# Early first projections, key rotations between them, and the convolution norm as a factor of output rows, in a hybrid decoder layer

**Profiler page.** The page is one execution under the profiler, slowest core; times in us unless marked ns, Lnnn a source line. Parts: engine busy times, 40 slices in busy tenths (PEclk is TensorE's granted clock), DMA queues, the critical chain, the costliest instruction groups (busy, mean ns, idle before and its releaser), DMA issues.

```text
span 1381.3 us, 16778 instructions
## 1 busy us (share of the span) xinstructions
PE 1328.4 (96%) x6385; PEld 1111.3 (80%) x6385; DVE 672.6 (49%) x1188; ACT 421.3 (31%) x733; POOL 544.0 (39%) x395
## 2 busy tenths in 40 slices
PE   7979999999998898999999999999999999999996
PEld 6956888888878897877888888888888888888885
DVE  3299999999969787258212212120303030302126
ACT  4357222231358788113311111202111111111115
POOL 2240555739998331027242323314132232322226
PEclk9989999999999999999999999999999999999998
DMA  5231112220111121212210101010120202010003
GB/s 192 54 85 31 47 47 54 61 59 3 31 35 43 28 81 73 97 46 91 92 62 31 61 31 61 30 61 32 59 71 20 91 2 89 30 61 30 30 0 122
DMA packets 67536, 76.81 MB, mean 56 GB/s; under 512 B 3460, under 2 KB 54936, under 8 KB 67480
## 3 DMA queue, kind: packets, MB, share of 16 engines
q1 hardware_dynamic: 67480, 76.08, 17.9%
HBM read 64.53 MB, written 4.19 MB: 50 GB/s over the span
## 4 chain that ended last, share of the span: by engine, by line
PE 86%; DVE 7%; POOL 2%; DMA 2%; ACT 1%; issue 1%; SPq 0%; POOLq 0%; DVEq 0%; ACTq 0%
PE banks L481 25%; PE banks L482 25%; PE banks L483 25%; PE banks L674 2%; PE banks L725 2%; POOL y L1428 1%; DVE scores L1507 1%; PE banks L695 1%; PE banks L696 1%; PE banks L639 1%; DMA xs<-in_x 1%; DMA gu_raw<-in_w_gate_up 1%; DVE qi_lo L1482 1%; DVE y L1750 1%; PE banks L640 1%
## 5 line engine op out<-in xcount | busy, mean ns | idle before, releaser
L481 PE MATMUL banks<-act_hi,gu_hi 128*128 128x512 f32 x704 | 274.2, 389 | 0.0
L483 PE MATMUL banks<-act_hi,gu_lo 128*128 128x512 f32 x704 | 273.9, 389 | 0.0
L482 PE MATMUL banks<-act_lo,gu_hi 128*128 128x512 f32 x704 | 273.9, 389 | 0.0
L1785 DVE TENSOR_TENSOR h_f<-banks,silu 128x512 f32<-128x512 f32 x40 | 27.7, 692 | 408.5 <-ACT silu L1098 408.5
L1374 POOL TENSOR_TENSOR h_lo<-h_f,h_hi 128x1024 fp32r<-128x1024 f32 x21 | 50.5, 2405 | 343.7 <-ACT h_hi L1102 331.9
L1523 DVE TENSOR_SCALAR_CACHE_REDUCE mask<-scores,small 128x384 bf16<-128x384 f32 (+1 forms) x186 | 163.7, 942 | 1.1
L1790 DVE TENSOR_TENSOR y<-banks,y 128x1024 f32<-128x1024 f32 x80 | 98.0, 1225 | 118.7 <-PE banks L483 118.7
L1369 POOL TENSOR_TENSOR gu_lo<-gu_raw,gu_hi 128x1024 fp32r<-128x1024 f32 x44 | 105.5, 2419 | 124.1 <-ACT gu_hi L1090 124.1
L483 PEld LDWEIGHTS banks<-act_hi,gu_lo 128*128 128x128 f32 x704 | 132.1, 188 | 27.4
L482 PEld LDWEIGHTS banks<-act_lo,gu_hi 128*128 128x128 f32 x704 | 132.1, 188 | 27.4
L481 PEld LDWEIGHTS banks<-act_hi,gu_hi 128*128 128x128 f32 x704 | 132.1, 188 | 27.4
(11 more groups left out here) (230 smaller groups left out, 2464.6 us busy)
## 6 DMA issues: line engine op xcount, KB each, us to landing
gu_raw<-in_w_gate_up SPq DMA_DIRECT2D x22, 1024.0 KB, 7.3
wd_raw<-in_w_down SPq DMA_DIRECT2D x11, 1024.0 KB, 4.9
w_raw<-in_w_in SPq DMA_DIRECT2D x32, 192.0 KB, 2.7
w_raw<-in_w_in SPq DMA_DIRECT2D x24, 256.0 KB, 2.9
xs<-in_x SPq DMA_DIRECT2D x8, 512.0 KB, 7.2
wo_raw<-in_w_out SPq DMA_DIRECT2D x16, 256.0 KB, 5.1
x_res<-in_x SPq DMA_DIRECT2D x16, 256.0 KB, 2.6
out<-y SPq DMA_DIRECT2D x8, 512.0 KB, 2.6
```

The lines of the kernel that those rows point to most:

```text
L481: pe.matmul(dst, a[0], b[0], start=first, stop=False)
L482: pe.matmul(dst, a[0], b[1], start=False, stop=False)
L483: return pe.matmul(dst, a[1], b[0], start=False, stop=last)
L1785: dve.tensor_tensor(h_f[:, j, cols_], ps[:, 2 * half + 1, :], silu[:, cols_], ALU.mult).then_inc(h_done, 1)
```

**Timings so far.**

| | before |
|---|---|
| time, median of 3 runs | 1381.45 us (1378.33 to 1385.29) |
| the profiled execution: time, span | 1383.35 us, 1381.3 us |
| busy: PE | 1328.4 us (96%) |
| busy: DVE | 672.6 us (49%) |
| busy: ACT | 421.3 us (31%) |
| busy: POOL | 544.0 us (39%) |
| chain that ended last: PE, DVE, POOL, DMA | 86%, 7%, 2%, 2% |

**Task.**

```python
proj = x @ w_in[layer]
q, k, v, qi, ki, wi, gate_b, gate_c, h = _split_cols(proj, IN_SPLIT_SIZES)
# q, k, qi, ki each get _apply_rope(.., cos, sin)
attn_out = _dsa_attention(q, k, v, qi, ki, wi)
conv_out = _short_conv(h, gate_b, gate_c, conv_w[layer])   # gate_b * causal conv of gate_c * h, 3 taps
g = mix_norm_g[layer]
mixed = concatenate([_rms_norm(attn_out, g[:512]), _rms_norm(conv_out, g[512:])])
x = _layer_norm(DEEPNORM_ALPHA * x + mixed @ w_out[layer], ln1_g[layer], ln1_b[layer])
# inside _dsa_attention: score = sum over heads of wi * relu(qi . ki), then top 256 keys per query
# _rms_norm: x * rsqrt(mean(x * x) + eps) * g
```

**Change tried.** Three things are rearranged.

First, the opening. The transposes of x blocks 2 to 7 are put between the matmuls of group 0, two blocks in each pair of token blocks, and eight weight slots instead of four are loaded among the x blocks; ScalarE and VectorE split x blocks and weights in the same order. VectorE rotates the keys and the four query heads that group 0 makes as soon as each block is out; the other four heads follow after group 1 (blocks 6 and 7 on GpSimd). The transposes of index blocks 0 to 3 go into the middle of pairs of group 1.

Second, the convolution's norm. GpSimd adds the four squared channel tiles, and TensorE sums the one tile left with a single column of ones, so that one number per token comes out. The convolution goes unscaled into the output projection. Its gains are put into the output weights; the attention rows are multiplied by the reciprocal of the convolution's norm factor, and the output rows by that factor (over alpha) as the residual is added, with the layer norm's epsilon divided by alpha squared.

Third, GpSimd rotates q blocks 0 to 3 ahead of six of the eight key weight slots, and q blocks 4 and 5 ahead of the k blocks.

```diff
-        half_neg = cols(20, 1)
+        half_neg = cols(336, NB)
+        conv_ms = cols(344, NB)
+        conv_root_neg = cols(352, NB)
+        conv_scale = cols(360, NB)
+        conv_inv = cols(368, NB)
...
+        ENTRY_WEIGHTS = {0: (0, 1), 1: (2, 3), 2: (4, 5), 3: (6, 7)}
...
             for b in range(NB):
                 sp.dma_start(xs[:, b, :], x_rows[b]).then_inc(x_loaded[b], 16)
-                if b < 4:
-                    load_w(b)
-            sp.dma_start(cosb[:], rope[0]).then_inc(const_loaded, 16)
...
+                for s in ENTRY_WEIGHTS.get(b, ()):
+                    load_w(s)
+                if b == 4:
+                    load_constants()
...
-            for s in range(4, NSLOT):
+            for s in range(KT, NSLOT):
...
             pe.wait_ge(ident_made, 1)
-            for n in range(2 * NB):
-                b, half = divmod(n, 2)
-                pe.wait_ge(x_loaded[b], 16)
-                if n >= 4:
-                    pe.wait_ge(xt_lo, n - 3)
-                for j in range(4):
-                    k = 4 * half + j
-                    t = pe.transpose(X_BANK[n % 4][:, j * P:(j + 1) * P], xs[:, b, k * P:(k + 1) * P], ident[:])
-                t.then_inc(xt_ready, 1)
...
-            def sum_squares(t):
-
-                pe.wait_ge(squared, t + 1)
-                if t == 0:
-                    pe.wait_ge(const_made, 1)
-                    pe.wait_ge(idx_lo, NB)
+
+            def turn_x(b):
+
                 for half in range(2):
-                    mm = pe.matmul(ps[:, 4 + half, :], ones, square[:, t % 2, half * 512:(half + 1) * 512],
-                                   start=(t == 0), stop=(t == CT - 1))
+                    n = 2 * b + half
+                    pe.wait_ge(x_loaded[b], 16)
+                    if n >= 4:
+                        pe.wait_ge(xt_lo, n - 3)
+                    for j in range(4):
+                        k = 4 * half + j
+                        t = pe.transpose(X_BANK[n % 4][:, j * P:(j + 1) * P], xs[:, b, k * P:(k + 1) * P], ident[:])
+                    t.then_inc(xt_ready, 1)
+
...
+            turn_x(0)
+            turn_x(1)
+
+            def sum_squares():
+
+                pe.wait_ge(square_added, CT - 1)
+                pe.wait_ge(const_made, 1)
+                pe.wait_ge(idx_lo, NB)
+                for b in range(NB):
+                    mm = pe.matmul(ps[:, 4, b:b + 1], square[:, 0, b * P:(b + 1) * P], ones[:, 0:1], start=True,
+                                   stop=True)
                 mm.then_inc(summed, 1)
...
+                pe.wait_ge(key_rotated, b + 1)
                 if b in POOL_BLOCKS:
                     pe.wait_ge(idx_rotated2, b - POOL_BLOCKS[0] + 1)
-                else:
-                    pe.wait_ge(idx_rotated, b + 1)
+                elif b in SEL:
+                    pe.wait_ge(idx_rotated, b - SEL[0] + 1)
...
                         continue
-                    if g == 1 and pair[1] == outs[-1]:
-                        for b in range(3):
-                            turn_idx(b)
                     for m in pair:
                         if m >= 4:
                             pe.wait_ge(proj_out, m - 3)
                         if m == IDX_TILES + 2:
                             pe.wait_ge(relu_ready, len(unit_idx))
-                    if g == 0:
-                        pe.wait_ge(xt_lo, 2 * tiles[pair[1]][2] + 2)
                     for k in range(KT):
+                        if g == 0 and k == 0:
+                            pe.wait_ge(xt_lo, 2 * tiles[pair[1]][2] + 1)
+                        elif g == 0 and k == KT // 2:
+                            pe.wait_ge(xt_lo, 2 * tiles[pair[1]][2] + 2)
+                        if g == 0 and k in (4, 6) and pair[1] != outs[-1]:
+                            turn_x(tiles[pair[1]][2] + k // 2 - 1)
+                        if g == 0 and k == 4 and pair[1] == outs[-1]:
+                            turn_parameters()
+                        if g == 1 and k == 4:
+                            for b in {outs[2]: range(3), outs[4]: (3,)}.get(pair[0], ()):
+                                turn_idx(b)
                         w = (g * KT + k) % 10
                         if m == outs[1]:
...
                                 mm.then_inc(w_used, 1)
-                    if between is not None and pair[0] == outs[2]:
-                        sum_squares(between)
+                    if kind == "k" and pair[0] == outs[2]:
+                        sum_squares()
...
                 project(g)
-                if g >= 3:
-                    sum_squares(g - 3)
-            project(2 + CT, between=CT - 1)
+            project(2 + CT)
...
-            splits(10)
+            x_high(0)
+            splits(2)
+            x_high(1)
+            splits(6)
+            x_high(2)
+            splits(KT)
+            x_high(3)
             def square_of(t):
                 act.wait_ge(conv_done, t + 1)
                 if t >= 2:
-                    act.wait_ge(summed, t - 1)
-                act.activation(square[:, t % 2, :], conv[:, t, :], ACT.Square).then_inc(squared, 1)
+                    act.wait_ge(square_added, t - 1)
+                act.activation(square[:, min(t, 1), :], conv[:, t, :], ACT.Square).then_inc(squared, 1)
...
-                if m == IDX_TILES - 2:
+                if m == NB + 2:
                     for b in range(3):
                         idx_high(b)
+                if m == NB + 4:
+                    idx_high(3)
                 if m in last_pairs:
-                    splits((last_pairs[m] + 1) * KT + 10)
+                    if m < NB:
+                        splits(10)
+                        copy_parameters()
+                    splits(18 if m < NB else 22)
                 copy_out(m)
-            idx_high(3)
+                if m < NB - 4 and m % 2 == 1:
+                    x_high(m + 3)
+                    x_high(m + 4)
             for b in SEL:
                 for h in range(HEADS):
                     relu_of((b - SEL[0]) * HEADS + h)
+                    if b == SEL[0] and h >= 4:
+                        splits(19 + h)
                 if b + 2 < NB:
                     idx_high(b + 2)
...
                     square_of(CT - 1)
-                if m == Q_TILE0 + 5:
-
-                    act.wait_ge(summed, CT)
-                    act.activation(conv_r[:], wide[:, 2048:3072], ACT.Sqrt, scale=1.0 / AW, bias=eps_col
-                                   ).then_inc(conv_root, 1)
+                if m == Q_TILE0 + NB + 5:
+
+                    act.wait_ge(summed, 1)
+                    act.activation(conv_ms, ps[:, 4, 0:NB], ACT.Copy, scale=1.0 / AW).then_inc(conv_mean, 1)
...
-                scale = chan[:, 12 + k:13 + k] if k < CT else 1.0
-                act.activation(wo_hi[half][:, k, :], wo_raw[:, k, :], ACT.Copy, scale=scale).then_inc(wo_high, 1)
+                act.activation(wo_hi[half][:, k, :], wo_raw[:, k, :], ACT.Copy, scale=chan[:, 12 + k:13 + k]
+                               ).then_inc(wo_high, 1)
             act.wait_ge(s_ready, NU)
...
+            def add_square(t):
+
+                pool.wait_ge(squared, t + 1)
+                pool.tensor_tensor(square[:, 0, :], square[:, 0, :], square[:, 1, :], ALU.add).then_inc(square_added, 1)
+                pool.wait_ge(square_added, t)
...
-                nh = HEADS + 1
+                nh = HEADS // 2
...
-                raw = idx_raw[:, b, :]
-                src, u, v = halves(raw[:, 0:576]), halves(rope_u2[:, 0:576]), halves(rope_v2[:, 0:576])
+                n = nh * HD
+                src, u, v = halves(idx_raw[:, b, 0:n]), halves(rope_u2[:, 0:n]), halves(rope_v2[:, 0:n])
                 pool.wait_ge(proj_out, NB + b - SEL[0] + 1)
-                pool.tensor_scalar(wi[:, b * HEADS:(b + 1) * HEADS], raw[:, 576:584], HEADS ** -0.5, 1.0, ALU.mult,
-                                   ALU.mult)
                 pool.tensor_tensor(u, src, cos, ALU.mult)
...
+                pool.tensor_tensor(src[:, :, 1, :], u[:, :, 1, :], v[:, :, 1, :], ALU.add).then_inc(idx_rotated2, 1)
+                pool.wait_ge(idx_rotated2, b - POOL_BLOCKS[0] + 1)
...
             for c in range(CT):
                 convolve(c, range((3 + c) * KT, (4 + c) * KT))
-            for s in range((3 + CT) * KT, (4 + CT) * KT):
+                if c >= 2:
+                    add_square(c - 1)
+            for s in range((3 + CT) * KT, (3 + CT) * KT + 2):
                 split_low(s)
+            add_square(CT - 1)
...
+            def root_conv():
+
+                pool.wait_ge(conv_mean, 1)
+                link(pool.tensor_scalar(conv_ms, conv_ms, EPS, 1.0, ALU.add, ALU.mult))
+                link(root(conv_root_neg, conv_ms))
+                pool.tensor_tensor(conv_inv, conv_ms, conv_root_neg, ALU.mult)
+                pool.tensor_scalar(conv_scale, conv_root_neg, 1.0 / ALPHA, 1.0, ALU.mult, ALU.mult
+                                   ).then_inc(conv_rooted, 1)
...
```

(182 more changed lines are left out.)

**Estimate beforehand.** The prediction took TensorE to bound the kernel except in the first 140 us, where x transfers, the first projection, then VectorE do. Savings of 2 + 8 + 4 = 14 us off 1381 gave 1367 us, range 1355 to 1376.

**Outcome.** New time over old: 0.9896, so faster.

| | before | after |
|---|---|---|
| median, timed beside each other, 5 runs each | 1384.47 us (1378.33 to 1385.29) | 1370.31 us (1369.84 to 1371.35) |
| ratio, 95% interval | | 0.9896 (0.9863 to 0.9928) |
| profiled execution: time, span | 1383.35 us, 1381.3 us | 1371.35 us, 1369.5 us |

What follows compares the result with a forecast made beforehand.

Steps and rivals of the forecast that it cites:

- 2 + 8 + 4: Predicted savings in us: 2 for the opening, 8 for the index stage, 4 for the convolution's norm; 14 off 1381.
- the opening and the index stage pass on what they gain: TensorE is nine tenths busy or more from 140 to 380 us, so early gains or losses move the end almost fully.
- An opening worth 1 to 3 us: Starting the first projection in TensorE's 8.2 us idle hole nets 1 to 3 us, despite moved transposes and four more weight splits.
- The feared waits: In the first projection, the first pair of tiles waits at every weight and block loads queue behind splits.
- An index term of 8 us: Index stage, bound by VectorE: rotating nine heads costs about 5 us a block; earlier and split rotations save 8 us.
- The first score 8 to 10 us earlier, the stage's end 7 to 9: Index stage: first score operation, at 79.81 us before, comes 8 to 10 us earlier; the stage ends 7 to 9 earlier.
- A norm term of 4 us: Convolution's norm: sixteen square-summing passes of 592 ns shrink to one column, saving TensorE 4 us; lost VectorE work counts nothing directly.
- Query rotations ahead of the key weights, no price: Query rotations move into time in which GpSimd waits for key weights; no gain or loss was counted.
- The strongest way to be slower: Weight waits, queued loads and a low clock end the first projection about 9 us later: 1390 us; slower had chance 0.05.

**Why the prediction was right in its sum and wrong in its terms.**

The main cause: three savings of nearly equal size on the path. Put back one at a time, the late rotations (with the index transposes where they stood) cost 5.2 us (1375.48 us), the late first projection 4.3 us (1374.59 us, though one of its four runs took 1370.74) and the old norm 4.6 us (1374.87 us), against 1370.31 us for the changed kernel. They add up to 14.1 us, and the change was worth 14.2 us. That the two agree so closely is partly chance: the changed kernel carries a loss of 2.9 us, told below, from a wait for transfers of 5.8 us. With the late projection or the old norm put back that wait was still there (5.8 and 5.7 us); with the rotations put back TensorE waited 4.7 us at that place, and for VectorE. No single part carries the gain. The forecast of 1367 us had 14 us as well, but as 2 + 8 + 4.

- **That the opening and the index stage pass on what they gain: right.** TensorE is busy throughout from 140 to 380 us in both kernels. The gain was 9.9 us at the start of the full convolution passes and 15.1 us at the first attention logits, the norm's part having come in between. The profiled executions then show only 11.8 us at the end, where the medians of the timed runs differ by 14.2. From the first logits to the output projection the six profiled kernels took 147.1 to 153.2 us, with granted clocks of 0.74 to 0.96 between 380 and 420 us. What makes this stretch longer or shorter was not tried, so a loss at the far end is not shown.
- **An opening worth 1 to 3 us, as transposes and splits get in the way: too small.** Group 0 ended 5.8 us earlier (51.50 to 45.71 us), and putting only the opening back cost 4.3 us by the medians. The feared waits did not come: TensorE's first projection matmul started at 9.61 us instead of 20.37, its waits of the first 20 us, apart from 5.1 us for x itself, were 0.6 us, and the granted clock from 20 to 40 us rose from 0.85 to 1.00. The six blocks of transposes between the matmuls cost about 0.8 us each.
- **An index term of 8 us, from a rotation of 5 us per block: too large.** In the kernel before, VectorE rotated four blocks with the same instructions: two took 2.6 us each, the other two 4.9 and 6.0 us. The long ones ran beside GpSimd's weight splits and rotations: there an operation of 128x288 elements took 1.27 us and not 0.45. The forecast read its price from a long one. In the changed kernel the four heads left behind group 1 take 1.4 us a block, with GpSimd idle beside them. With the rotations put back the time rose 5.2 us. On such pairs the Trainium skill, in "SBUF — State Buffer", section "Who interferes with whom", says that a VectorE instruction with two inputs in SBUF contends with a GpSimd instruction that reads SBUF; the trace agrees, with 0.45 against 1.27 us. But not every such instruction was longer: the product of 128x576 elements in the same block took 0.74 us beside the splits and 0.75 without them.
- **The first score 8 to 10 us earlier, the stage's end 7 to 9: both passed, and the difference between them was not foreseen.** The first score came 13.5 us earlier, the end of the stage only 9.9 us. At the first score the parts do not simply add: it came 4.2 us later with the opening put back and 5.7 us later with the rotations put back, together 9.9 of the 13.5. By the traces most of the rest is the rotation that took 6.0 us before: with the rotations alone put back it took 2.7 us, with GpSimd idle beside it. What was lost behind the first score is one wait: in the changed kernel ScalarE splits four weight slots between the relus of the first query block; the loads behind them wait for free buffers, and the transfers that spread the next query block stand behind those loads in one queue. TensorE waited 5.8 us for them. With the transfers issued ahead of three of the loads that wait was gone, the stage ended 4.1 us earlier, and the kernel took 1367.44 us, 2.9 us less. A term too small, a term too large and a loss that the sum did not hold came out near the forecast together.
- **A norm term of 4 us, from TensorE alone: right, and a little small.** The sixteen wide passes became sixteen of one column, which together took 1.84 us. With the old norm put back the kernel took 4.6 us more, and the way from the convolution to the first logits 5.2 us more. In the trace of the kernel before, four of the wide passes push the matmuls behind them back by 1.7 us, an estimated 6.9 us for all sixteen, against 1.8 us for the narrow ones: 5.1 us. So the sums alone account for the longer way, and the reciprocal of 6.6 us and the scalings of 7.1 us that VectorE lost were worth nothing by themselves.
- **Query rotations ahead of the key weights, no price: nothing speaks against it.** The three parts put back leave 0.1 us for it, less than the runs scatter. GpSimd's idle time only moved: before, it waited 24.1 us for the high parts of the key weights and 0.3 us for those of v; after the change it does not wait for the former, but 6.1 us for the high parts of the value weights and 16.0 us for those of v. The order alone was not run.
- **The strongest way to be slower, 1390 us through waits at every weight of the first pair: did not happen;** the pair ran without a wait between its matmuls.

**What to carry to other kernels.**

Price an operation of VectorE from several of its instances, and look at what GpSimd did beside each: the same rotation cost 2.6 or 4.9 to 6.0 us. When work is put earlier, follow the queue of transfers too: a load that waits for its buffer holds back whatever is issued behind it, here for 4.1 us of the stage. A sum that comes out right can hide terms that do not, and putting the parts back one at a time shows it at a cost of one run each.

**What was not expected of the hardware.**

Some two-input VectorE operations stretched to almost three times their length beside GpSimd's subtractions (0.45 to 1.27 us at 128x288), and even a scaling of eight columns went from 0.17 to 0.86 us, while the 128x576 product between them kept its 0.74 us. When the transfers were moved and TensorE's one wait of 5.8 us went, the granted clock from 60 to 80 us rose from 0.87 to 1.00.
